# Routing and shared expert in one program, routed group by group

## The diff under test

The two stages become one program, `stage_route_and_shared`. Each group is picked, ranked and sent by itself: an expert's slots now start at a fixed place (expert number times T), so that a rank needs only the running sum over earlier tiles (`before_t`), and the used blocks are gathered at the end with two indirect DMAs at row numbers that `place` works out. Groups 2 and 3 stay in SBUF after the scores, so that the shared expert takes them first (`order`); the rows of groups 0 and 1 are fetched, transposed and split again. The shared expert's weights are loaded in the routing loop, two row blocks after each tile from tile 6 on, through three buffers where there were six, and the slots' first fill is 1 MB. `send(0)` stands ahead of the splits of tiles 12 to 15; `pick(i + 1)` and `send(i + 1)` stand ahead of `silu(i)`. `residual`, `store` and the products are the same.

```diff
-    def load(self, sp):
-        for n, (src, _, _, w) in enumerate(self.jobs):
+    def load(self, sp, start=0, end=None):
+        for n, (src, _, _, w) in list(enumerate(self.jobs))[start:end]:
             u = n % self.depth
             if n >= self.depth:
                 sp.wait_ge(self.ready, n - self.depth + 1)
...
-    def cut_hi(self, act):
-        for n, (_, hi, _, w) in enumerate(self.jobs):
+    def cut_hi(self, act, start=0, end=None):
+        for n, (_, hi, _, w) in list(enumerate(self.jobs))[start:end]:
...
-def stage_route(nc, ident, x_dram, w_router, scores):
...
-def stage_shared_and_dispatch(nc, ident, x_dram, acc_dram, slots_dram, sh_gate, sh_up, sh_down, bias_in, scores,
-                              routing):
+def stage_route_and_shared(nc, ident, x_dram, acc_dram, slots_dram, w_router, sh_gate, sh_up, sh_down, bias_in,
+                           routing):
     J = GRP // P
     HC = HID // P
+    order = (2, 3, 0, 1)
+    shared_tiles = [J * g + j for g in order for j in range(J)]
+    again = [J * g + j for g in order[2:] for j in range(J)]
+    fetched = list(range(NT)) + again
...
-        sp_w = Splitter(st, D, 6)
+        sp_w = Splitter(st, D, 3)
...
-                pool.wait_ge(inited, 32)
+                pool.wait_ge(inited, 16 * 9)
                 n = 0
                 for g in range(NG):
                     pool.wait_ge(pairs_ready, g + 1)
...
+                pool.wait_ge(blk_ready, 1)
+                for a in range(2):
+                    pool.indirect_dma_start(slots_in[:, a, :, :].rearrange("q c w -> q (c w)"), None, slot_rows,
+                                            bass.IndirectOffsetOnAxis(ap=blk_i[0:HALF, a:a + 1], axis=0))\
+                        .then_inc(slots_loaded, 16)
+                pool.wait_ge(slots_loaded, 32)
...
+                def load_a(n):
+                    if n >= 2:
+                        sp.wait_ge(ta_ready, n - 1)
+                    t = fetched[n]
+                    sp.dma_start(xa[:, n % 2, :], x_dram[t * P:(t + 1) * P, :]).then_inc(a_loaded[n % 2], 16)
...
+                for n in range(2, NT):
+                    load_a(n)
+                    if n == 4:
+                        sp.wait_ge(empty_ready, 1)
+                        for a in range(E * ROW // P):
+                            sp.dma_start(slot_rows[a * P:(a + 1) * P, :], empty[:, :, :].rearrange("q c w -> q (c w)"))\
+                                .then_inc(inited, 16)
+                        sp.dma_start(slot_rows[E * ROW:, :], empty[0:1, :, :].rearrange("q c w -> q (c w)"))\
+                            .then_inc(inited, 16)
+                        sp.wait_ge(z_ready, 1)
+                        for dram in (x_dram, acc_dram):
+                            sp.dma_start(dram[T:ROWS, :], one_hot[:, 0:2, :, :].rearrange("p a b e -> p (a b e)"))\
+                                .then_inc(z_stored, 16)
+                    if n >= 6:
+                        sp_w.load(sp, 2 * (n - 6), 2 * (n - 6) + 2)
+                load_a(NT)
+                load_a(NT + 1)
+                for n in range(2):
+                    load_r(n)
+                for n in range(NT):
+                    if NT + 2 + n < len(fetched):
+                        load_a(NT + 2 + n)
+                    if n + 2 < NT:
+                        load_r(n + 2)
+                    store(n)
...
+                def ranks(g):
+                    pe.wait_ge(chosen_ready, g + 1)
+                    if g < 2:
+                        pe.wait_ge(s_ready, 1 if g == 0 else NG)
+                    else:
+                        pe.wait_ge(out_ready, J * (g - 1))
+                    for j in range(J):
+                        cols = slice(j * E, (j + 1) * E)
+                        pe.matmul(rank(g)[:, cols], upper[:, :], chosen[:, j, :], start=True, stop=False)
+                        last = pe.matmul(rank(g)[:, cols], ones[:, :], before_t[:, J * g + j, :], start=False, stop=True)
+                    last.then_inc(rank_ready, 1)
...
+                        if c == 2 and between < NG:
+                            ranks(between)
...
+                for n in range(J):
+                    transposes(n)
+                pe.wait_ge(router_cut, 4)
+                for g in range(NG):
+                    if g == 2:
+                        pe.wait_ge(consts, 10)
+                        ranks(0)
+                    if g + 1 < NG:
+                        for n in range(J * (g + 1), J * (g + 2)):
+                            transposes(n)
+                    logits(g)
+                    back(g)
+                for i in range(NG):
+                    up(i, i + 1)
+                    if i == 0:
+                        pe.wait_ge(sp_w.ready, dn_cut)
+                    for j in range(J):
+                        if i < 2:
+                            transposes(NT + J * i + j)
+                        down(i, j)
+                        if i == NG - 1:
+                            place(j)
...
+                for n in range(NT):
+                    cut(n)
+                    if n % J == J - 1 and n > J:
+                        finish(n // J - 1)
+                    if n >= 7:
+                        sp_w.cut_hi(act, 2 * (n - 7), 2 * (n - 7) + 2)
+                finish(NG - 1)
+                for i in range(NG):
+                    silu(i)
+                    if i < 2:
+                        for j in range(J):
+                            cut(NT + J * i + j)
...
                 def send(g):
-
                     ts = slice(J * g, J * g + J)
                     full = [P, J, TOPK, E]
-                    s.then(dve.tensor_tensor(one_hot[:, :, :, :], idxf[:, ts, :].unsqueeze(3).to_broadcast(full),
+                    dve.wait_ge(rank_ready, g + 1)
+                    dve.tensor_tensor(slot[:, :, :], rank(g).rearrange("p (t e) -> p t e", e=E),
+                                      first_slot[:, :].unsqueeze(1).to_broadcast([P, J, E]), ALU.add).then_inc(slot_ready, 1)
+                    dve.wait_ge(chosen_ready, g + 1)
+                    s.then(dve.tensor_tensor(one_hot[:, :, :, :], idxf[:, :, :].unsqueeze(3).to_broadcast(full),
                                              num[:, 0:E].unsqueeze(1).unsqueeze(1).to_broadcast(full), ALU.is_equal))
-                    for src, dst in ((slot, slot8), (scores, gate8)):
+                    dve.wait_ge(slot_ready, g + 1)
...
+                for n in range(2 * J):
+                    cut(n)
+                dve.wait_ge(consts, 10)
+                dve.wait_ge(bias_loaded, 16)
+                s.then(dve.tensor_copy(blk[:, :], blk_i[:, :]))
+                pick(0)
+                for n in range(2 * J, 3 * J):
+                    cut(n)
+                dve.wait_ge(z_stored, 32)
+                send(0)
+                for n in range(3 * J, NT):
+                    cut(n)
+                for i in range(NG):
+                    if i + 1 < NG:
+                        pick(i + 1)
+                        send(i + 1)
+                    silu(i)
                     for j in range(J):
-                        if g + 1 < NG:
-                            cut(g + 1, j)
-                        residual(g, j)
+                        if i < 2:
+                            cut(NT + J * i + j)
+                        residual(J * i + j)
+                        if i == NG - 1:
+                            place(j)
...
-    slots = dram("slots", TAB * P, 2)
+    slots = dram("slots", E * T + P, 2)
...
```

More of the change, by code:

```diff
@@ new lines, in stage_route_and_shared, with tp @@
+        h_product, z_stored, router_loaded, router_cut = (st.sem(n) for n in (
+            "h_product", "z_stored", "router_loaded", "router_cut"))
+        lg_ready, lg_copied, tb_ready, s_ready = (st.sem(n) for n in ("lg_ready", "lg_copied", "tb_ready", "s_ready"))
+        def tp(n):
+            bank = 2 * (n % 2) if n < NT else 0
+            return ps[:, bank:bank + 2, :].rearrange("p b n -> p (b n)").rearrange("p (k n) -> p k n", k=KC)
+        gu = ps[:, 2:6, :]
+        acc = ps[:, 6:8, :].rearrange("p b n -> p (b n)")
@@ L1718, in _ @@
-                load_a(0, 0, 0)
-                load_a(1, 0, 1)
-                load_a(2, 1, 0)
-                load_a(3, 1, 1)
-                sp.wait_ge(empty_ready, 1)
-                for a in range(2):
-                    sp.dma_start(slots_v[:, a, :, :], empty[:, :, :]).then_inc(inited, 16)
-                sp.wait_ge(z_ready, 1)
-                for dram in (x_dram, acc_dram):
-                    sp.dma_start(dram[T:ROWS, :], zero[:, :]).then_inc(z_stored, 16)
-                sp_w.load(sp)
@@ L1730, in _ @@
-                for t in (J, J + 1):
-                    load_a(t, t // 2, t % 2)
-                for t in range(2):
-                    load_r(t, 0, t)
-                with sp.Fori(0, (NT - J - 2) // 2) as i:
-                    for u in range(2):
-                        load_a(2 * i + u + J + 2, i + J // 2 + 1, u)
```

(212 more changed lines are left out.)

235 lines of the change are left out of this document (123 added, 112 removed).

## What the kernel has to compute

```python
scores = sigmoid(hf @ w_router)                       # T x 64
biased = scores + router_bias
group_score = top_k(biased.reshape(N, 8, 8), 2)[0].sum(-1)
_, top_groups = top_k(group_score, 4)                 # 4 of 8 groups stay
_, idx = top_k(where(expert_mask, biased, NEG_INF), 8)
gates = take_along_axis(scores, idx) ; gates = gates / gates.sum(-1) * 2.5
# each (row, expert) pair gets a slot: expert's first block + rank among its rows
buf_tok[dest], buf_w[dest] = tok, gate                # blocks of 128, one expert each
y = (silu(xb @ exp_gate[e]) * (xb @ exp_up[e])) @ exp_down[e]
routed = zeros.at[buf_tok].add(y * buf_w)
shared = (silu(hf @ sh_gate) * (hf @ sh_up)) @ sh_down
return routed + shared
```

## Baseline

| what | value |
|---|---|
| median of three runs | 3470.2 us |
| profiled execution, its own time | 3469.7 us |
| its span | 3467.8 us |
| TensorE busy | 2982.1 us (86%) |
| VectorE busy | 1698.7 us (49%) |
| ScalarE busy | 1409.4 us (41%) |
| GpSimd busy | 1007.3 us (29%) |
| slot writes (L1694), 128 of them | 135.3 us busy, mean 1057 ns |

### One profiled run, no edit

The page is one execution under the profiler, slowest core; times in us unless marked ns, Lnnn a source line. Parts: engine busy times, 40 slices in busy tenths (PEclk is TensorE's granted clock), DMA queues, the critical chain, the costliest instruction groups (busy, mean ns, idle before and its releaser), DMA issues. The chain is left out here.

```text
span 3467.8 us, 54078 instructions
## 1 busy us (share of the span) xinstructions
PE 2982.1 (86%) x15050; PEld 2473.6 (71%) x15051; DVE 1698.7 (49%) x2973; ACT 1409.4 (41%) x2176; POOL 1007.3 (29%) x1241
## 2 busy tenths in 40 slices
PE   7897859997996599765876999999999999999990
PEld 6786639886784467554655888888888788888870
DVE  3200347764771344526723554555556554555436
ACT  2121126664340344421103555555556555555532
POOL 1000000000121011302773444444445445444434
PEclk9998979985998799976897999999999999999995
DMA  3343143443663311232436788888888888888855
GB/s 130 103 162 141 49 188 120 152 151 104 206 186 119 103 67 67 86 122 89 140 98 249 226 243 234 254 239 242 248 258 269 241 271 239 229 250 238 233 110 212
DMA packets 198175, 612.88 MB, mean 177 GB/s; under 512 B 35002, under 2 KB 66626, under 8 KB 168386
## 3 DMA queue, kind: packets, MB, share of 16 engines
q1 hardware_dynamic: 134914, 385.57, 31.6%
q0 software_dynamic: 55216, 186.28, 22.4%
q10 hardware_dynamic: 7952, 39.85, 2.9%
HBM read 442.08 MB, written 169.55 MB: 176 GB/s over the span
## 5 line engine op out<-in xcount | busy, mean ns | idle before, releaser
L101 PE MATMUL exp_gu<-exp_gu_hi,exp_xt_hi 128*128 x1280 | 515.6, 403 | 7.0 <-DVE exp_gu_lo L2232 5.4
L103 PE MATMUL exp_gu<-exp_gu_hi,exp_xt_lo 128*128 x1280 | 502.5, 393 | 0.0
L102 PE MATMUL exp_gu<-exp_gu_lo,exp_xt_hi 128*128 x1280 | 500.1, 391 | 0.0
L2232 DVE TENSOR_TENSOR exp_gu_lo<-exp_raw_gu,exp_gu_hi (+1 forms) x128 | 293.4, 2293 | 165.9 <-ACT exp_gu_hi L2170 165.9
L2298 POOL TENSOR_TENSOR exp_gate_tile<-exp_gate_tile 128x1 f32<-128x1 f32 x160 | 97.2, 607 | 769.0 <-DMA acc<-exp_out,exp_put_rows 518.3
L101 PEld LDWEIGHTS exp_gu<-exp_gu_hi,exp_xt_hi 128*128 128x128 f32 x1280 | 243.1, 190 | 52.5 <-issue 7.6
L103 PEld LDWEIGHTS exp_gu<-exp_gu_hi,exp_xt_lo 128*128 128x128 f32 x1280 | 241.1, 188 | 52.6
L2299 POOL DMA_INDIRECT acc<-exp_out,exp_put_rows x160 | 267.9, 1675 | 31.9 <-issue 23.5
L101 PE MATMUL exp_y<-exp_dn_hi,exp_ht_hi 128*128 x640 | 265.0, 414 | 13.4 <-ACT exp_out L2194 9.8
L102 PEld LDWEIGHTS exp_gu<-exp_gu_lo,exp_xt_hi 128*128 128x128 f32 x1280 | 242.2, 189 | 45.5
L2242 DVE TENSOR_TENSOR exp_xt_lo<-exp_tp,exp_xt_hi 128x1024 fp32r<-128x1024 f32 x161 | 197.0, 1224 | 117.7 <-ACT exp_xt_hi L2181 117.4
(11 more groups left out here) (335 smaller groups left out, 6352.9 us busy)
## 6 DMA issues: line engine op xcount, KB each, us to landing
exp_raw_gu<-in_exp_gate SPq DMA_DIRECT2D x64, 1024.0 KB
exp_raw_gu<-in_exp_up SPq DMA_DIRECT2D x64, 1024.0 KB
exp_raw_dn<-in_exp_down SPq DMA_DIRECT2D x64, 1024.0 KB, 11.5
qt<-qk_out ACTq DMA_DIRECT2D x12, 1024.0 KB, 6.0
kt<-qk_out ACTq DMA_DIRECT2D x12, 1024.0 KB, 6.0
attn_q_t<-qt SPq DMA_DIRECT2D x12, 1024.0 KB, 5.9
attn_k_t<-kt SPq DMA_DIRECT2D x12, 1024.0 KB, 8.1
attn_v_t<-v SPq DMA_DIRECT2D x12, 1024.0 KB, 10.3
```

The costliest lines, as they stand in the source:

```text
L101: pe.matmul(out, a_hi, b_hi, start=first, stop=False)
L102: pe.matmul(out, a_hi, b_lo, start=False, stop=False)
L103: return pe.matmul(out, a_lo, b_hi, start=False, stop=last)
L2232: dve.tensor_tensor(by_chunk(gu_lo, s, part), raw_chunk(s, part), f32(by_chunk(gu_hi, s, part)), ALU.subtract).then_inc(gu_cut, 1)
```

## Expected

GpSimd's slot writes were taken to bound the kernel before, TensorE's order after. Routing to 1604, rounds to 1797, then 17 and 8 put the experts at 1823 instead of 1834, 11 us saved: 3459 us, range 3430 to 3484.

## Measured

Run time went down by 0.62%.

| | before | after |
|---|---|---|
| median of nine runs each | 3470.2 us | 3454.82 us |
| profiled execution, its own time | 3469.7 us | 3457.28 us |
| its span | 3467.8 us | 3455.7 us |

The ratio after to before is 0.9938, with a 95% interval of 0.991 to 0.9966: 15.4 us less by the medians, where 11 were forecast.

A forecast was written before the change was run, and what follows sets the result against it.

The forecast's parts named there:

- the slot writes: GpSimd's writes end the stage before the change: 1.4 us each, 178 us in all, last at 1826.12, experts at 1834.14.
- Writing each group's slots when that group is sent moves the end to TensorE: Chain split into four, 45 us of writes per group; the fourth group's end near 1790, hidden, and TensorE's order paces the end.
- the shared expert was put 19 us later: End of routing: slower tile loading, with the scores between, puts the shared expert's start at 1604.
- a row tile was put at about 8 us: Routing from tile 8 on: load 3.5, transposes 2, splits and hand-overs 2.7 in series, where it was under 3.
- A row load was put at 3.5 us: Routing: time to load one row tile, taken from tile 6 of the kernel before.
- Four rounds of the shared expert of 55, 55, 53 and, to the last gate, 28 us: Shared expert from its start at 1604: these rounds lead to the last gate at 1797.
- 17 us for its tiles: Shared expert after the last gate: its four tiles take 17 us.
- the tail: After the shared expert's tiles: bounds, gather and hand-over take 8 us, experts starting about 1823.
- the 5 us that a send was to add to a round of 49.7: Shared expert's rounds: ranks come after three quarters of the first products, so a 12.5 us send delays the gate some 5 us.
- that a group's writes start when the group is sent: GpSimd: each group's 32 writes, 45 us, start at that group's send.
- The strongest way to the other side: Loads take 6 us behind 2 MB of fills, rounds 3 more; experts near 1850, time 3486 us; slower given 0.22.
- the forecast's 2 us a tile: Routing from tile 8 on: the transposes' share of the about 8 us a tile.

## Afterwards

### Why the prediction was right

The prediction said four things.

**What bounded the kernel before: the slot writes. Right.** TensorE's last shared product ended at 1811.77 us, the last of GpSimd's 128 writes to the slots was issued at 1826.12, and the experts started at 1834.14. With half of the writes left out of the kernel before, the experts started 11.6 us earlier in the stage, though no product was taken away.

**Writing each group's slots when that group is sent moves the end to TensorE. Right, and this is the main cause.** The last write is issued 34 us earlier (1791.99), before TensorE is done. What went is the time between TensorE's last product and the experts: 22.4 us before, 6.2 after, 16.2 less, against 15.0 by which the experts start earlier in the profiles and 15.4 by which the median fell. With half of the writes left out of the changed kernel the gather of the slots started at the same place in the stage (333.6 and 333.95 us), so the writes no longer count. The last product itself ends at almost the same place, 1811.77 before and 1812.96 us after, because two opposite changes cancel: the shared expert starts 17.7 us later in the stage, and from there to its last product it takes 16.0 us less. So what is left of the whole change is what went behind that product.

**The routing takes longer: the shared expert was put 19 us later. Right in mechanism and size.** From tile 8 on a row tile was put at about 8 us, one after the other, as each row load waits in SyncE's queue behind a weight load that has no free buffer; it took 8.1 to 9.1 us, but for 15.6 between tiles 11 and 12, where the scores stand. A row load was put at 3.5 us; those behind the weight loads landed after 3.4 us at least and 3.6 at the median. The Trainium skill, "DMA: Bandwidth & Descriptors", section "Anatomy of one DMA — SWDGE (gpsimd) path", fits a DMA that GpSimd issues by 2.0 us plus the bytes over 436e3, which makes an estimate of 3.2 us for 512 KB. These loads are issued by SyncE, and the measured 3.6 us decides here. The shared expert started at 1602.56 where 1604 was forecast. That the queue order does this, and not the memory, was shown by splitting the weight blocks one tile sooner in the changed kernel, so that their buffers come free sooner. With the same bytes the shared expert started 29.8 us earlier in the stage, the DMA engines moved 151 GB/s instead of 86 from 40 to 95 us into it, and the whole kernel took 3414.15 us against 3462.56 before. So the change brought 15 us and left twice that in one offset of a loop.

**Four rounds of the shared expert of 55, 55, 53 and, to the last gate, 28 us; then 17 us for its tiles and 8 from the last product to the experts (the tail). Sizes right within 2 us each, but wrongly added up, and one of them right in part by luck.** From the first product of a round to that of the next it took 55.5, 54.6 and 55.0 us, and 27.9 from there until the last gate (the silu product) was ready; its tiles took 17.5 and the tail 6.2. From 1604 the forecast's own terms come to 1795 at the last gate and 1820 for the experts' start, not to the 1797 and 1823 that it gave; this is 3 of the 4 us by which the measured 1819.15 was missed. With the right sum it would have said 14 us saved, not 11.

The luck is in the 5 us that a send was to add to a round of 49.7. That round of the kernel before held two sends already, and TensorE waited 9.3 us for its gate there. In the changed kernel the round with one send took 5.6 us more, but only 2.0 of them in the wait for the gate (11.4 us). The other 3.6 are in TensorE's own stretches: 24.6 us instead of 22.8 for the first products, among which the next group's ranks now stand, and 19.4 instead of 17.6 for the second products and transposes. The mechanism does hold: a gate with a send ahead of it makes TensorE wait 11.4 to 12.2 us, the fourth, which has none, 6.0.

The rounds hide two opposite changes. From the first product to the first gate it was 61.6 us before, when ranks and bounds of all rows and the first send stood ahead of that gate, and is 31.3 now: 30.3 less. From there to the last product it was 164.8 and is 179.1, 14.3 more, of which 8.9 are longer waits for the three gates left.

**One step missed: that a group's writes start when the group is sent.** For the first group they did not. Its pairs were done at 1570.11 us, and GpSimd, held by the splits of the shared expert's weights until 1602.14, wrote first at 1602.32. It cost nothing, as the last write (1791.99) was still 19 us ahead of the gather. With the first send moved behind the splits of the last four tiles the first write came 4 us later in the stage, and the stretch changed by 0.8 us. So the early place of the first send carries none of the gain; what comes of sending all groups late no run shows.

**The strongest way to the other side, row loads of 6 us because 2 MB of fills share their queue, and rounds 3 us longer, came in part.** The two row loads right behind the fills took 6.1 and 6.4 us, and TensorE sat idle 6.0 us for the first of them. The later ones took 3.6 us at the median, and the rounds came as forecast.

### What to carry to other kernels

Find which engine is done last and which work stands behind it; here the gain was the 16 us between TensorE's last product and the experts, and what moved ahead of that product cost nothing as long as the product itself did not move. Where two kinds of loads share one issuing queue, follow the buffer that the second kind waits for: if it comes free only after work on the first kind's newest tile, the loads run one at a time, and one step more of distance takes that away (with it the kernel took 48 us less than before, without it 15). A step that is sent early gains nothing if the engine that takes it up is busy until later, or if what it feeds is not what ends last.

### What the runs showed of the hardware

TensorE's clock stood at either of two levels in the routing, 2.4 and 1.2 GHz. The eight transposes of a tile took 1.09 us at a granted clock of 1.00 (tile 7 of the changed kernel, behind the transposes of tiles 5 and 6), and 1.97 us at 0.50 (tile 8, after 6.33 us idle):

```profile
1506.39 1.09 PE L1682 MATMUL shared_ps<-all_ident,shared_xa 128*128 128x128 f32 x8 [1.89 <-DMA shared_xa<-x]
...
1520.42 1.97 PE L1682 MATMUL shared_ps<-all_ident,shared_xa 128*128 128x128 f32 x8 [6.33 <-DMA shared_xa<-x]
```

The same 55 us of the stage, from 40 to 95 us after its start, before, changed, and with the weights split one tile sooner (busy us and instructions of TensorE, its weight loads, VectorE, ScalarE and GpSimd, then granted clock, DMA share, GB/s):

```profile
1518.01:1573.01 55.00, 32.95 (x157) 26.54 (x155) 12.72 (x13) 13.46 (x18) 2.58 (x11) 0.78 0.35 114
```

```profile
1517.49:1572.49 55.00, 20.83 (x92) 16.99 (x92) 28.14 (x64) 10.77 (x20) 9.73 (x11) 0.59 0.27 86
```

```profile
1509.85:1564.85 55.00, 31.13 (x153) 26.18 (x154) 41.15 (x132) 15.10 (x26) 21.98 (x22) 0.75 0.46 151
```

In this stretch of the changed kernel, whose row loads come one at a time, the mean granted clock was 0.59, near the lower level; before, and with the weights split one tile sooner, it was 0.78 and 0.75. Tiles 8 to 15 of the changed kernel all took 1.97 us for their transposes, which the forecast's 2 us a tile had in it. At the upper level they would take 0.88 us less each, 7 us in all by an estimate from the two rows above. How much of the 17.7 us by which the shared expert starts later comes from the clock is open, as tiles of the kernel before took 1.97 us too.

Most of GpSimd's writes to the slots (128 pairs of 8 bytes, one indirect DMA) took 0.96 us with 0.30 us of issue ahead of them, so they came 1.26 us apart; over the 128 writes of the kernel before it was 1.4 us on average.
